# Two-layer hybrid decoder trunk on eight cores: where fp32 weights are rounded and written back, and a later planned order inside the mixer

### What is the reference?

```python
D_MODEL, BATCH, SEQ, DEPTH = 1024, 8, 2048, 2
N_META, D_FF = 16, 2816

def swiglu(x, w_in, w_out):
    gate, up = jnp.split(x @ w_in, 2, axis=-1)
    return (jax.nn.silu(gate) * up) @ w_out

def hybrid_mixer(u, w_in, w_out, ...):
    p = u @ w_in
    lru_x, lru_g, sc_b, sc_c, sc_x, rw = jnp.split(p, IN_SPLIT_IDX, axis=-1)
    y_lru = group_rms_norm(rg_lru_mixer(lru_x, lru_g, ...), lru_norm_g, LRU_BLOCKS)
    y_sc = group_rms_norm(short_conv_mixer(sc_b, sc_c, sc_x, sc_conv_w), sc_norm_g, SC_GROUPS)
    y_rw = rwkv7_mixer(rw, ...)     # 8 heads of 64, a state of 64 x 64 for each head
    y = jnp.concatenate([y_lru, y_sc, y_rw], axis=-1)
    return y @ w_out

def reference(x, meta_tokens, norm_g, ...):
    h = jnp.concatenate([meta, x], axis=1)
    for l in range(DEPTH):
        g = norm_g[l]
        h = h + 0.5 * rms_norm(swiglu(rms_norm(h, g[0]), ffn1_w_in[l], ffn1_w_out[l]), g[1])
        m = hybrid_mixer(rms_norm(h, g[2]), mix_w_in[l], mix_w_out[l], ...)
        h = h + rms_norm(m, g[3])
        h = h + 0.5 * rms_norm(swiglu(rms_norm(h, g[4]), ffn2_w_in[l], ffn2_w_out[l]), g[5])
    return h[:, N_META:]
```

### What does the change do?

In the first layer the first feed-forward of block 0 and the mixer of block 0 take their weights through the cast and write nothing back; block 1 takes them through the cast again and writes the rounded tiles, and blocks 2 to 4 load those. The other three sets of weights (second feed-forward of layer 0, both feed-forwards and the mixer of layer 1) stay as they were. The planned order moves: mixers start 20 units later, the steps of the inverse stand 5.0 units apart (3.2 before), those of the chain of 13 chunks 8.6 (8.0), the bonus sum comes 19.0 after its pair's start (13.0), and the last feed-forward 336 after the last mixer's start (320). The load of a unit's input stands no earlier than 23 units after the step that writes it. `BKT` and `UV` get a fourth buffer. The setup is issued after the first weight loads, the first input load ahead of the constants.

```diff
@@ -39,18 +39,18 @@
 NM = NL * NBLK
 LW = 310.0
 LF = LW * NM / (NF - 2)
-M0 = [25.0 + LW * i for i in range(NM)]
+M0 = [45.0 + LW * i for i in range(NM)]
 TPAIR, PS = 16.0, 20.0
 TC = TPAIR + 4 * PS + 2
-CS = 8.0
-TCH = TC + 24
+CS = 8.6
+TCH = TC + 31
 TY = TCH + NCH * CS + 4
-TO = TY + 18
+TO = TY + 21
 TLC = TPAIR + 4 * PS + 1
 
 
 def f_start(k):
-    return -130.0 if k == 0 else M0[NM - 1] + 320.0 if k == NF - 1 else (k - 1) * LF
+    return -130.0 if k == 0 else M0[NM - 1] + 336.0 if k == NF - 1 else (k - 1) * LF
 
 
 def f_len(k):
...
-PRE = sorted([(-170.0 if k == 0 else M0[NM - 1] + 302.0 if k == NF - 1 else clear(f_start(k - 1) + 0.63 * f_len(k - 1), 24.0), "f", k) for k in range(NF)]
+PRE = sorted([(-170.0 if k == 0 else M0[NM - 1] + 318.0 if k == NF - 1 else clear(f_start(k - 1) + 0.63 * f_len(k - 1), 24.0), "f", k) for k in range(NF)]
...
-    return max(t + 6.0, t_in(n - 1, JT) + 1.0) if kind == "f" and 0 < n < NF - 1 else t + 6.0
+    return max(t + 8.5, t_in(n - 1, JT) + 1.0) if kind == "f" and 0 < n < NF - 1 else t + 8.5
 
 
...
 
+def h_load_t(v):
+
+    t, kind, n = PRE[v]
+    src = source(kind, n)
+    return max(t - 15.0, pre_u(v - 1) + 7.5 if v else -1e9, POST_T[src] + 23.0 if src else -1e9)
+
...
-WI = load_table(NF * JT, 3, "wi", "ci", lambda n: FF[n // JT][2] == 0)
-WO = load_table(NF * 2 * KC, 4, "wo", "co", lambda n: FF[n // (2 * KC)][2] == 0)
-MW = load_table(NM * NTILE, 4, "mw", "cm", lambda n: n // NTILE % NBLK == 0)
+def f_keep(l, w):
+
+    return 1 if (l, w) == (0, 0) else 0
+
+
+def f_rounding(k):
+
+    l, w, b = FF[k]
+    keeps = b == f_keep(l, w)
+    return keeps or b == 0, keeps
+
+
+def m_rounding(i):
+    keeps = i in (1, NBLK)
+    return keeps or i == 0, keeps
+
+
+WI = load_table(NF * JT, 3, "wi", "ci", lambda n: f_rounding(n // JT)[0])
+WO = load_table(NF * 2 * KC, 4, "wo", "co", lambda n: f_rounding(n // (2 * KC))[0])
+MW = load_table(NM * NTILE, 4, "mw", "cm", lambda n: m_rounding(n // NTILE)[0])
...
-    BKT = sb("BKT", [3, 2, 4, 64], BF16)
-    UV = sb("UV", [3, 2, 4, 64], BF16)
+    BKT = sb("BKT", [4, 2, 4, 64], BF16)
+    UV = sb("UV", [4, 2, 4, 64], BF16)
...
+        load_h(0)
         e.dma_start(out=consts, in_=consts_d).then_inc(S["ld"], 16)
...
-                        q.wait_ge(f"hs{c % 4}", POST_N[src], c)
-                    e.dma_start(out=hb[:, :, 0:w], in_=h_s[:, :, c0:c0 + w].rearrange("c p t -> p c t")).then_inc(*q.dma("hb", v))
+            for v in range(1, len(PRE)):
+                yield h_load_t(v)
+                load_h(v)
 
...
             for k, (l, w, b) in enumerate(FF):
                 for j in range(JT):
                     n = k * JT + j
-                    if b == 0:
+                    cast, keep = f_rounding(k)
+                    if keep:
                         yield t_in(k, j)
                         q.wait_dma(*WI[n])
                         e.dma_start(out=win_s[l, w, j], in_=f_wi[:, n % 3].rearrange("p k c -> p (k c)")).then_inc(*q.dma(f"si{n % 3}", n))
-                    else:
+                    if not cast:
                         yield t_in(*divmod(n - 2, JT))
-                        n0 = FF.index((l, w, 0)) * JT + j
                         q.wait_ge("f_u", *divmod(n - 3, JT))
                         q.wait_ge(f"si{n % 3}", n - 3)
+                        n0 = FF.index((l, w, f_keep(l, w))) * JT + j
                         q.wait_ge(f"si{n0 % 3}", n0)
...
-                    if b == 0:
+                    cast, keep = f_rounding(k)
+                    if keep:
                         yield t_out(k, x / 2)
                         q.wait_dma(*WO[n])
                         e.dma_start(out=wout_s[l, w, x // 2, x % 2], in_=f_wo[:, n % 4].rearrange("p k c -> p (k c)")).then_inc(*q.dma(f"so{n % 4}", n))
-                    else:
+                    if not cast:
                         k1, x1 = divmod(n - 4, 2 * KC)
                         yield t_out(k1, (x1 + 1) / 2)
-                        n0 = FF.index((l, w, 0)) * 2 * KC + x
                         q.wait_ge("f_o", k1, x1)
                         q.wait_ge(f"so{n % 4}", n - 4)
+                        n0 = FF.index((l, w, f_keep(l, w))) * 2 * KC + x
                         q.wait_ge(f"so{n0 % 4}", n0)
...
-                    if b == 0:
+                    cast, keep = m_rounding(i)
+                    if keep:
                         yield tile_t(i, x)
                         q.wait_dma(*MW[n])
                         e.dma_start(out=mix_s[l, t], in_=m_w[:, n % 4].rearrange("p k c -> p (k c)")).then_inc(*q.dma(f"sm{n % 4}", n))
-                    else:
+                    if not cast:
                         i1, x1 = divmod(n - 4, NTILE)
                         yield tile_t(i1, x1) + 1.0
-                        n0 = l * NBLK * NTILE + x
                         q.wait_ge("proj", i1, x1)
                         q.wait_ge(f"sm{n % 4}", n - 4)
+                        n0 = (l * NBLK or 1) * NTILE + x
                         q.wait_ge(f"sm{n0 % 4}", n0)
                         e.dma_start(out=m_w[:, n % 4].rearrange("p k c -> p (k c)"), in_=mix_s[l, t]).then_inc(S[MW[n][0]], 16)
...
-                yield t + 3.0
+                yield t + 5.0
...
+                    q.wait_dma("lora_ld", 9 * NL)
+                    q.wait_ge("setup", 0)
+                    q.wait_ge("zero", 0)
                     q.wait_ge("lob", i)
                     q.wait_ge("lo4", i)
...
-                    yield tp + 13.0
+                    yield tp + 19.0
...
-                            yield M0[i] + TC + (g // 2) * 4 * CS + 6.0 + 3.2 * lev
+                            yield M0[i] + TC + (g // 2) * 4 * CS + 6.0 + 5.0 * lev
...
-                    yield t + 2.0
+                    yield t + 2.6
...
-                    yield t + 4.0
+                    yield t + 5.2
...
-                    yield t + 4.5
+                    yield t + 5.7
...
-                        yield tl + 6.0 + 0.5 * ax
+                        yield tl + 7.5 + 0.5 * ax
...
-        q.wait_ge("setup", 0)
-        q.wait_ge("zero", 0)
-        q.wait_dma("lora_ld", 9 * NL)
+        q.wait_ge("ones", 0)
         interleave(pre(), post(), ffn_in(), ffn_out(), pairs(), groups(), chain(), groups_lc(), ends())
...
-                yield t + 5.0
+                yield t + 7.0
...
-                    s = (i * NG + g) % 3
-                    i0, g0 = divmod(i * NG + g - 3, NG)
+                    s = (i * NG + g) % 4
+                    i0, g0 = divmod(i * NG + g - 4, NG)
...
-                            yield M0[i] + TC + n * 4 * CS + 6.8 + 3.2 * lev
+                            yield M0[i] + TC + n * 4 * CS + 6.8 + 5.0 * lev
...
-                    yield t + 2.6
+                    yield t + 3.3
                     q.wait_ge("cu", i, c)
                     r = slice(32 * par, 32 * par + 32)
-                    act(out=UV[r, (i * NG + g) % 3, par].rearrange("p a b -> p (a b)"), in_=M.bank("u", i, c)[r, 0:256], func=AF.Copy).then_inc(*q.sig("ua", i, c))
-                    yield t + 5.5
+                    act(out=UV[r, (i * NG + g) % 4, par].rearrange("p a b -> p (a b)"), in_=M.bank("u", i, c)[r, 0:256], func=AF.Copy).then_inc(*q.sig("ua", i, c))
+                    yield t + 6.6
                     q.wait_ge("cy", i, c)
                     act(out=yrw[:, :, c * CH:(c + 1) * CH], in_=M.bank("y", i, c)[:, 0:128].rearrange("p (a t) -> p a t", a=4), func=AF.Copy).then_inc(*q.sig("yo", i, c))
...
-                    yield tp + 16.0
+                    yield tp + 19.6
...
-                            yield M0[i] + TC + n * 4 * CS + 7.4 + 3.2 * lev
+                            yield M0[i] + TC + n * 4 * CS + 7.4 + 5.0 * lev
...
-                    yield t + 2.6
+                    yield t + 3.3
                     q.wait_ge("cu", i, c)
                     r = slice(64 + 32 * par, 96 + 32 * par)
-                    e.tensor_copy(out=UV[r, (i * NG + g) % 3, par].rearrange("p a b -> p (a b)"), in_=M.bank("u", i, c)[r, 0:256]).then_inc(*q.sig("ud", i, c))
-                    yield t + 4.8
+                    e.tensor_copy(out=UV[r, (i * NG + g) % 4, par].rearrange("p a b -> p (a b)"), in_=M.bank("u", i, c)[r, 0:256]).then_inc(*q.sig("ud", i, c))
+                    yield t + 5.9
                     q.wait_ge("cs", i, c)
...
         q = Queue(e, S, counts, made)
-        e.memset(ones_bf, 1.0).then_inc(*q.sig("zero", 1))
-        e.memset(ones_bd, 0.0).then_inc(*q.sig("zero", 2))
-        e.memset(gate_w, 0.0).then_inc(*q.sig("zero", 3))
-        e.memset(VP, 0.0).then_inc(*q.sig("zero", 4))
-        e.memset(E1, 1.0).then_inc(*q.sig("zero", 5))
-        for n, x in enumerate((rz, vz, E2, kkn, kp, bvec)):
-            e.memset(x, 0.0).then_inc(*q.sig("zero", 6 + n))
-        q.wait_ge("zero", 11)
-        e.memset(ones_bd[0:64, 0:64], 1.0)
-        e.memset(ones_bd[64:128, 64:128], 1.0).then_inc(*q.sig("zero", 0))
...
         def in_loads():
```

(72 more changed lines are left out.)

### What did one profiled run look like?

The page is one execution under the profiler, slowest core; times in us unless marked ns, Lnnn a source line. Parts: engine busy times, 40 slices in busy tenths (PEclk is TensorE's granted clock), DMA queues, the critical chain, the costliest instruction groups (busy, mean ns, idle before and its releaser), DMA issues.

```text
span 3781.4 us, 85158 instructions; the slowest of 8 cores (3755.2 to 3781.4 us)
## 1 busy us (share of the span) xinstructions
PE 3043.2 (80%) x30256; PEld 1622.6 (43%) x30256; DVE 1829.2 (48%) x3277; ACT 1975.9 (52%) x3989; POOL 676.2 (18%) x1017
## 2 busy tenths in 40 slices
PE   4658888876788778878987897898778878988956
PEld 2324444443344434444543454454344444444523
DVE  1126546533555365356546555543555455456432
ACT  2236556533564555466556555644464555466523
POOL 2120212022201220131031203011202220112031
PEclk8888999998999899999998999999899989999978
DMA  9966666378844668864377656346778653655353
GB/s 186 212 187 171 169 205 204 112 181 233 227 136 134 192 175 201 209 225 155 130 215 194 166 181 217 126 154 183 178 187 217 210 166 120 193 170 165 121 170 128
DMA packets 250524, 671.64 MB, mean 178 GB/s; under 512 B 31360, under 2 KB 62592, under 8 KB 250112
## 3 DMA queue, kind: packets, MB, share of 16 engines
q1 hardware_dynamic: 186752, 478.91, 39.1%
q0 software_dynamic: 63360, 187.28, 23.2%
HBM read 615.81 MB, written 136.12 MB: 199 GB/s over the span
## 4 chain that ended last, share of the span: by engine, by line
PE 50%; DMA 15%; ACT 13%; issue 11%; DVE 9%; POOL 2%; ACTq 0%; DVEq 0%; SPq 0%; POOLq 0%
PE bank L508 12%; PE bank L489 11%; PE bank L494 8%; PE bank L518 8%; PE bank L714 3%; DMA f_wi<-ffn_win 3%; DMA h_s<-hp_t 2%; PE bank L459 2%; DMA win_s<-f_wi 2%; DMA f_wi<-win_s 2%; POOL hp_t L1335 1%; ACT f_sgb L747 1%; DMA f_wo<-ffn_wout 1%; ACT f_sgb L745 1%; ACT p_sqb L757 1%
## 5 line engine op out<-in xcount | busy, mean ns | idle before, releaser
L489 PE MATMUL bank<-f_xn,f_wi 128*128 128x416 bf16 x3520 | 763.8, 364 | 232.6 <-DMA f_wi<-ffn_win 120.5
L508 PE MATMUL bank<-f_hidb,f_wo 128*128 128x416 bf16 x3520 | 709.2, 357 | 46.4 <-DMA f_wo<-ffn_wout 23.9
L494 PE MATMUL bank<-f_xn,f_wi 128*128 128x416 bf16 x3520 | 736.1, 354 | 7.5 <-DVE f_sgb L1042 6.4
L489 PEld LDWEIGHTS bank<-f_xn,f_wi 128*128 128x128 bf16 x3520 | 345.1, 103 | 545.8 <-issue 322.7
L1042 DVE TENSOR_TENSOR f_sgb<-f_sgb,bank 128x416 f32<-128x416 f32 x440 | 256.0, 582 | 506.3 <-ACT f_sgb L749 504.9
L508 PEld LDWEIGHTS bank<-f_hidb,f_wo 128*128 128x128 bf16 x3520 | 345.9, 102 | 348.4 <-issue 113.5
L494 PEld LDWEIGHTS bank<-f_xn,f_wi 128*128 128x128 bf16 x3520 | 345.1, 102 | 301.1 <-issue 69.1
L745 ACT ACTIVATE f_sgb<-bank 128x416 f32<-128x416 f32 x440 | 224.7, 511 | 378.8 <-PE bank L489 361.3
L518 PE MATMUL bank<-m_u,m_w 128*128 128x417 bf16 (+3 forms) x1840 | 369.2, 347 | 11.8 <-DMA m_w<-mix_w 5.5
L1335 POOL TENSOR_TENSOR hp_t<-hp_t,f_ob 128x416 f32<-128x416 f32 x160 | 175.3, 1096 | 720.3 <-DVE f_ob L1034 702.1
L1047 DVE TENSOR_TENSOR f_hidb<-f_sgb,bank 128x416 bf16<-128x416 f32 x440 | 256.8, 584 | 49.1 <-DVE f_sgb L1042 39.3
(11 more groups left out here) (199 smaller groups left out, 3936.3 us busy)
## 6 DMA issues: line engine op xcount, KB each, us to landing
f_wi<-win_s SPq DMA_DIRECT2D x352, 512.0 KB, 4.2
f_wo<-wout_s SPq DMA_DIRECT2D x256, 352.0 KB, 3.4
m_w<-mix_s SPq DMA_DIRECT2D x248, 256.0 KB, 3.2
f_wi<-ffn_win POOLq DMA_DIRECT2D x88, 512.0 KB, 8.4
win_s<-f_wi SPq DMA_DIRECT2D x88, 512.0 KB, 6.2
h_s<-hp_t POOLq DMA_DIRECT2D x160, 208.0 KB, 4.4
hb<-h_s SPq DMA_DIRECT2D x20, 1664.0 KB, 10.0
hp_t<-h_s POOLq DMA_DIRECT2D x160, 208.0 KB, 5.4
```

What stands on the lines that cost most here:

```text
L489: ins = e.matmul(bk[:, 0:NB], lhsT=f_wi[:, n % 3, c, 0:128], rhs=f_xn[:, c, :], start=(c == 0), stop=(c == KC - 1))
L494: ins = e.matmul(bk[:, 0:NB], lhsT=f_wi[:, n % 3, c, 128:256], rhs=f_xn[:, c, :], start=(c == 0), stop=(c == KC - 1))
L508: ins = e.matmul(bk[:, 0:NB], lhsT=f_wo[:, n % 4, c, :], rhs=f_hid[:, half * 11 + c, :], start=(half + c == 0), stop=(half * 11 + c == JT ...
```

### How long did it take before?

| | before |
|---|---|
| median of 3 runs | 3797.45 us (3796.08 to 3973.55) |
| the profiled execution's own time, and its span | 3782.96 us, 3781.4 us |
| spans of the 8 cores | 3755.2 to 3781.4 us |
| granted TensorE clock, mean of a core | 0.920 to 0.924 |
| TensorE busy (matmul) | 3043.2 us, 80% |
| ScalarE busy | 1975.9 us, 52% |
| VectorE busy | 1829.2 us, 48% |
| GpSimd busy | 676.2 us, 18% |
| hardware queue q1: MB, share of 16 engines | 478.91 MB, 39.1% |
| software queue q0: MB, share of 16 engines | 187.28 MB, 23.2% |

### What happened to the run time?

Run time went down by 2.8%.

The changed kernel takes 0.9722 of the time of the kernel before (95% interval 0.967 to 0.9775), so it is 2.8% faster: of the 3797 us before, about 3692 remain. The profiled execution spans 3685.0 us on its slowest core, 96.4 us less than the 3781.4 before.

A forecast was written before the change was run, and what follows sets the result against it. DMA was taken to bound the first feed-forward, TensorE's in-order stream the time between the ends. 3797 - 45 + 55 + 10 - 90 - 35 + 25 = 3717 us, with a higher clock 3710, range 3635 to 3800.

The forecast's parts named there:

- the casts: First feed-forward, without write-backs, gains 45 us; block 1 loses 55 us; second mixer block loses 10 us.
- the later order: Between the ends: later places in TensorE's in-order stream gain 90 us, and the input load's later place 35 us.
- the bonus sum: In the mixers: waited 90.5 us for its operand; with the inverse, some 90 of 133 us filled by feed-forward work.
- the inverse: In the mixers: waited 42.9 us; shares with the bonus sum the gain of some 90 us.
- the input load: Loads of bf16 tiles stood behind a waiting input load, 70.0 us in all; its later place gives back 35.
- the clock: Whole kernel: a slightly higher granted clock from fewer pauses takes 3717 us to 3710.
- The end: Last mixer's projection moves past the feed-forward beside it, by about 40 planned units: 25 us lost.

### Why the prediction came out near, and which of its steps failed

The forecast was 3710 us with a range of 3635 to 3800; 0.9722 of 3797 us is 3692. That it came so near is in part luck. By the medians over the cores the start cost 20 us that had no term, the casts cost 8 us where 20 had been forecast, and the later order brought some 150 us where 132 had been forecast for the bonus sum, the inverse, the input load and the clock together; these misses cancel. The end cost 26 us where 25 had been forecast. Inside the 132 us the parts were wrong.

**The main cause.** The later order inside the mixer makes the kernel faster. The changed kernel with the old casts ran at 0.9713 of the time before, and the old order with the new casts and the later input load at 0.9981. Within the order, the bonus sum moved back alone left 0.981, and the bonus sum and the spacing of inverse and chain moved back together left 1.0007. The time comes mostly out of the 14 feed-forwards and the mixers beside them between the fifth and the nineteenth: 2589 us before, 2475 after, 2565 with both moved back (medians over the cores).

**The casts, right in kind and near in size.** The forecast was 45 us off the first feed-forward, 55 back in the second, 10 in the second mixer block. In the new order the casts moved the first by 226.7 - 180.9 = 46 us, cost the second 40 (221.5 instead of 181.7 us) and the next three 14: 8 us lost where 20 had been forecast. The price per tile, taken from the queues' share of the DMA engines, carried over. Queues from the end of the first feed-forward to the end of the second, before and then after:

```profile
q1 hardware_dynamic: 11116, 27.81, 41.3%
q0 software_dynamic: 3645, 7.62, 19.2%
```

```profile
q0 software_dynamic: 8628, 23.45, 63.4%
q1 hardware_dynamic: 8160, 22.41, 29.2%
```

A share of 0.61 became 0.93: the slack of the second feed-forward took the moved work, at the price of 40 us.

**The order, near in sum and wrong in its parts.** The forecast gave 90 us to the bonus sum and the inverse, because TensorE had waited 90.5 and 42.9 us for them, and nothing to the chain. Moving the bonus sum back cost 42 us in the middle, less than half of its wait. Moving the inverse back alone cost 4 us in the middle of one profile and some 10 us over the spans of all executions, though its wait nearly doubled, from 32.1 to 59.3. Moving inverse and chain back together cost 64 us in the middle and 61 over the spans, so some 50 are those of the chain's spacing and start, whose waits before were each small (24.9 us for `Wb`, 26 for `UV`, 21.7 for `m_cat`). The failed step is that the forecast priced a place in an in-order stream by the wait that is booked to it; the chain's place, the largest part, had no term in the sum at all. A wait taken away turns in part into another one: with the bonus sum late, TensorE waited 48.8 us for the gate, with it early 20.0.

**The input load, mostly wrong.** The forecast gave 35 us to the later place of the input load, ahead of which bf16 tiles had waited 70.0 us. With the later load and the moved casts alone, in the old order, the kernel ran at 0.9981 (0.9954 to 1.0009), and the wait for bf16 tiles still came to 51.2 us. The casts had cost 8 us in the new order; if they cost as much in the old one, the load's place was worth at most some 25 us, an estimate from the lower end of that interval. The longest wait of the 70.0, 30.1 us in the second feed-forward, only changed its name there: TensorE waited 29.3 us for the squares of the same input. It is gone in the changed kernel, where the mixer also starts later. The wait for bf16 tiles shrank to 14.3 us only together with the rest of the order.

**The end, right in size, and only in part by the path forecast.** 25 us were forecast, 26 came (172.4 to 198.2). They were to come from the last mixer's output projection moving past the feed-forward beside it. It did move. Projection, the mixer's sum of squares and the last feed-forward's input load before (the feed-forward's own sum stands at 3609.2):

```profile
L714 PE MATMUL bank<-m_cat,m_w x64: 336/339/339, 3575.8 to 3596.6; 128*128 128x416 bf16 x64
L459 PE MATMUL bank<-yrw,ones_bf x8: 339/339/339, 3600.6 to 3601.9; 128*128 128x416 bf16 x8
3629.41 10.39 DMA hb<-h_s
```

And after (the feed-forward's sum stands at 3487.4):

```profile
L750 PE MATMUL bank<-m_cat,m_w x64: 336/339/339, 3484.6 to 3497.2; 128*128 128x416 bf16 x64
L492 PE MATMUL bank<-yrw,ones_bf x8: 336/338/339, 3498.7 to 3499.9; 128*128 128x416 bf16 x8
3498.58 0.56 POOL outT L1384
3538.30 9.48 DMA hb<-h_s
3551.08 2.94 PE bank L492 x8
```

The load started 20 us after the feed-forward's sum before, and 51 after. A second thing stands in that way, which the forecast did not have: GpSimd now writes that feed-forward's output (`outT`) and only then adds the mixer's residual, on which the load waits. The planned numbers say why. The mixer's residual step was planned at 3087 and that of the feed-forward at 3104; now the mixer's is at 3125, so they changed places, on GpSimd as on the engines that feed it (the numbers are those before neighbouring steps are pushed 22 apart). With the spacing of inverse and chain put back it is planned at 3107, still behind. There the projection was done before the feed-forward's sum again (its last matmul started at 3557.4, the sum at 3558.3), yet the load started 51 us after that sum and the end stayed at 197 us. So the swap on GpSimd alone is enough for the whole loss. The later projection alone would cost less: the load began 29 us after the mixer's sum before, which from 3498.7 gives 3527, or 40 us after the feed-forward's sum; that is an estimate, and no run kept the projection late without the swap.

**The clock, too small.** 7 us were allowed for fewer pauses; TensorE was busy 45 us less with the same matmuls. The granted clock accounts for it: at 0.921 of full speed over 3781 us 299 us are lost, at 0.930 over 3685 us 258, an estimate of 41 us less. This is no part of its own beside the order: of the 42 us that the bonus sum moved back cost in the middle, 17 were longer matmuls and 25 idle time, and of the 64 of the spacing 25 and 37 (medians, which need not add up). The trace shows the two levels, 1.2 and 2.4 GHz. The eight matmuls at 3551.08, after a pause of 51 us, start 347 ns apart from the second on; the eight of the sum at 3487.4, in an unbroken stream, start 176 ns apart. The Trainium skill, page "TensorE: Matmul & The Clock Gate", section "Wait — 56ns, not 53.3ns?", gives start to start as the columns over 1.2 GHz when throttled and over 2.4 GHz plus about 2.5 ns when not. For 416 columns that comes, as an estimate, to 347 and 176 ns, and this trace agrees with both.

**The start, not foreseen.** With the first input load ahead of the constants and the casting loads issued at once, TensorE began at 40.4 us instead of 20.8; it did so in every kernel with the new setup (40.8 to 41.4), and began at 21.4 in the one with the old. ScalarE's setup waited until 34.04 us for a constant table of 67 KB. The last section shows the lines.

### What carries over to other kernels?

Price a move in an in-order stream by undoing it on the chip, not by the wait booked to it: here a step that had waited 90 us was worth 42, another whose wait grew by 27 cost 4 to 10, and steps with small waits were worth some 50. When a stage bound by DMA sheds work onto a neighbour with slack, count both from the queues' shares; here it came out nearly even. After shifting a planned order, list which steps of an engine changed places near the end, where nothing fills the gap: one swap on GpSimd kept the last input load 51 us behind a feed-forward's sum instead of 20, also where the projection had come back to its old place.

### What did the runs show of the hardware?

Small loads issued within 3.3 us landed after 30 us. TensorE's first step needs the input block, but ScalarE, which squares it, also sits behind a setup that reads three constant tables (`consts_sb`, `gsb`, `pv_sb`). The chain of waits of the changed kernel at its start (start, us, what):

```profile
3.27 30.69 DMA pv_sb<-pv
34.04 1.28 ACT L761
...
37.53 3.08 ACT p_sqb L791 x2
40.74 2.95 PE bank L492 x8
```

Its DMA issues up to 50 us (count, KB each, us to landing):

```profile
hb<-xT SPq DMA_DIRECT2D x1, 1600.0 KB, 26.8
f_wi<-ffn_win POOLq DMA_DIRECT2D x3, 512.0 KB, 13.9
f_wo<-ffn_wout POOLq DMA_DIRECT2D x4, 352.0 KB, 23.5
consts_sb<-consts SPq DMA_DIRECT2D x1, 688.0 KB, 29.6
pv_sb<-pv SPq DMA_DIRECT2D x1, 67.0 KB, 30.7
```

And the start of the kernel before, from its timeline:

```profile
2.93 0.94 SPq L388 DMA_DIRECT2D hb<-xT  x1
6.19 1.28 ACT L727 ACT_TABLE_LOAD   x1 [6.19 <-DMA pv_sb<-pv]
18.36 1.82 POOL L1286 DMA_DIRECT2D f_wi<-ffn_win  x3
19.00 3.07 ACT L757 ACTIVATE p_sqb<-hb 128x1664 bf16<-128x1664 f32 x2 [10.04 <-DMA hb<-xT]
```

Before, the constants came first and the casting loads only at 18.36 us: ScalarE began at 6.19 us and the input was there at 19.00. After, the constants stood behind the input load and beside seven casting loads: ScalarE began at 34.04, and the input itself took 26.8 us instead of 16. So the last of the tables, 67 KB that stood in one queue behind the input and a table of 688 KB, set the start, and not the input itself: issued at 1.56 us it had landed by 28.4, which alone would have cost some 9 us of the 20 (an estimate). The Trainium skill, page "DMA: Bandwidth & Descriptors", section "Queues, rings and completion order", says that each DMA engine takes turns between the queues that have work for it. This trace agrees as far as it goes: the input load took 26.8 us instead of 16.0 while the other queue had seven casting loads. How the 20 us split between the order of the loads and the early casts was not tried.

The cast queue took 6.6 us of the DMA engines for each MB that it counts and the hardware queue 2.8 (50 to 200 us of the kernel before), with all eight cores loading.
